# The last 4 MB of expert weights by column halves, and the final norm's weight, root and stores dealt out anew

## The chip, the core and the metric

The kernel runs on one core of a Trainium2 chip. The metric is the device time of one execution in microseconds; of several runs the median is given. Times inside the execution are counted from the start of the profiled span.

## What is computed

One layer of a decoder trunk on 256 tokens of width 1024 in float32: a norm, one wide projection, three mixing branches (attention, a recurrent mixer, a pooling mixer), their gated sum through an output matrix, then a mixture of 32 experts (each token takes two), and a final norm. What matters here is the end:

```python
# an expert: w1, w3 of 1024 x 512, w2 of 512 x 1024
(jax.nn.silu(xb @ w1[e]) * (xb @ w3[e])) @ w2[e]
...
out = jax.ops.segment_sum(y, tok_s, num_segments=T)
...
x = x + hier_moe(...)
# final norm
y = xf * lax.rsqrt(jnp.mean(xf * xf, axis=-1, keepdims=True) + RMS_EPS)
return (y * g.astype(jnp.float32)).astype(x.dtype)
```

## The kernel before

The program is written by hand for each engine: a block per engine with its own instruction order, and semaphores between them. The first part computes the trunk; then the experts go by in eight groups of four (a quad). SyncE issues every weight transfer from one queue, in order. A quad has three TensorE groups: w1 and w3 for its four experts at once, each expert in its own strip of 32 columns of the array with its up to 32 tokens (L947), then, after ScalarE's SiLU, VectorE's product and a transpose, w2 (L972). The result, 128 rows of 1024, is copied from PSUM banks 5 and 6 to `y_rows` and scattered to the tokens by a matmul with a selection matrix `selT`, which adds into PSUM banks 0 to 3 (bank 2t + half holds 128 tokens t and 512 columns half). These banks hold x and the sum of all experts.

The change concerns the last quad and what follows.

- SyncE (L416 to L432): the last quad's w2 is fetched as four parts of 1 MB with k = 0 and 1 (semaphore `last_in[0]`), four of 512 KB with k = 2 (`last_in[1]`) and four of 512 KB with k = 3 (`last_in[2]`); k counts the 128-row pieces of w2's 512 rows. Then it waits for the results and issues three stores: the first 128 tokens whole, the second 128 by halves of the columns.
- TensorE (`last_down_group`, L991, and L1042 to L1048): for each k in turn both column halves for the four experts; a wait for `last_in` ahead of k = 0, 2 and 3; then, half by half, the copied `y_rows` (`last_y0` by VectorE, L1711, `last_y1` by ScalarE, L1245) are scattered, four matmuls that each raise `scattered`. A float32 matmul is two passes in the trace.
- ScalarE (L1268 to L1284): for each scattered bank a square with a sum over its columns; after the first half a small instruction with the norm's epsilon, after the second the root (L1278). Then it scales the columns 512 to 1023 of both token blocks.
- VectorE (L1722 to L1734): four products of a PSUM bank with the norm's weight `final_b` (L1726), reciprocals of the roots (L1730), and the scaling of columns 0 to 511 (L1733).
- GpSimd builds constants and masks at the start, copies blocks at L497, fetches the norm's weight (L499) and broadcasts it to all partitions (L501); that is its last work.

Of the kernel before, what the change touches and what calls it, by code (L numbers as in the profile page):

```python
# [12 lines left out]
P = 128  # L13
T = 256
# [87 lines left out]
def trunk_and_experts(nc, x, head, trunk, shared, exp_w1, exp_w3, exp_w2, final_norm_g, out):  # L102
    with ExitStack() as ctx:
# [77 lines left out]
        def chunks(ap):  # L181
# [68 lines left out]
        last_in = [ctx.enter_context(nc.semaphore(f"last_in{n}")) for n in range(3)]  # L250
# [10 lines left out]
                "fssq fbias froot frstd_ok scaled_ok outd_ok outa_ok last_half last_y0 last_y1 first_done "  # L261
# [64 lines left out]
        def matrix_at(j, d, c, e):  # L326

            if d == 0 and c == 1:
                return single_place[4 + e], single_in[4 + e], 16
            if d == 0 and c == 2 and e == 0:  # L330
                return early_place, early_in, 16
            place, arrived, count = pair_at(j, d, 2 * c + e // 2)
            return place[:, e % 2 * PIECE:(e % 2 + 1) * PIECE], arrived, count

# [12 lines left out]
        def _(sp):  # L347
# [73 lines left out]
            for k in (2, 3):  # L421
                for e in range(QUAD):
                    part_dma(sp, pair_at(pairs, 1, 5)[0][:, (k - 2) * PIECE:(k - 1) * PIECE], last_in[k - 1], 2, last + e,
                             k, k + 1, e)
            sp.wait_ge(s["outd_ok"], 1)
            sp.wait_ge(s["outa_ok"], 1)
            sp.dma_start(out[0, 0:P, :], out_sb[:, 0, :]).then_inc(s["out_done"], 16)
            sp.wait_ge(s["outd_ok"], 2)
            sp.dma_start(out[0, P:T, 0:512], out_sb[:, 1, 0:512]).then_inc(s["out_done"], 16)
            sp.wait_ge(s["outa_ok"], 2)  # L430
# [5 lines left out]
        def _(g):  # L436
# [64 lines left out]
            nc.gpsimd.partition_broadcast(final_b[:], final_b[0:1, :]).then_inc(s["bcastf_ok"], 1)  # L501

        @block.tensor
        def _(pe):
# [439 lines left out]
            def strip(e):  # L944
                return slice(CAP * e, CAP * (e + 1))
# [45 lines left out]
            def last_down_group(j):  # L991
                pe.wait_ge(last_in[0], 64)
                for k in range(HC):
                    if k >= 2:
                        pe.wait_ge(last_in[k - 1], 64)
                    for n in range(2):
                        for e in range(QUAD):
                            if k < 2:
                                w = pair_at(j, 1, 4)[0].rearrange("p (e k n c) -> p e k n c", e=QUAD, k=2, n=2)[:, e, k, n, :]
                            else:  # L1000
                                w = pair_at(j, 1, 5)[0].rearrange("p (k e n c) -> p k e n c", k=2, e=QUAD, n=2)[
                                    :, k - 2, e, n, :]
                            mm = pe.matmul(ps[strip(e), 5 + n, :], hidT[:, k, strip(e)], w,
                                           start=(k == 0), stop=(k == HC - 1))
                        if k == HC - 1:
                            mm.then_inc(s["last_half"], 1)

            def quad(j, d, b, more):
# [23 lines left out]
                if more:  # L1032
                    pe.wait_ge(s["xga_ok"], i + 1)
                    pe.wait_ge(s["xgb_ok"], i + 1)
                    down_group(j, d)
                    pe.wait_ge(s["y_ok"], i * 2 + 2)
                    for t in range(TT):
                        for half in range(2):
                            pe.matmul(ps[:, 2 * t + half, :], selT[b][:, t * P:(t + 1) * P],  # L1039
                                      y_rows[:, half * 512:(half + 1) * 512], start=False, stop=False, skip_group_check=True)  # L1040
                else:
                    last_down_group(j)  # L1042
                    for half in range(2):
                        pe.wait_ge(s[f"last_y{half}"], 1)
                        for t in range(TT):
                            pe.matmul(ps[:, 2 * t + half, :], selT[b][:, t * P:(t + 1) * P],
                                      y_rows[:, half * 512:(half + 1) * 512], start=False, stop=True,
                                      skip_group_check=True).then_inc(s["scattered"], 1)  # L1048
# [13 lines left out]
        def _(a):  # L1062
# [165 lines left out]

            def load_silu_table(count):
                a.wait_ge(s["table_ok"], count)  # L1230
                a.activation(small[:, 59:60], small[:, 4:5], ACT.Silu).then_inc(s["table_ok"], 1)

            def quad(j, d, b, more):
# [3 lines left out]
                if more:  # L1237
                    gathered_copy(1 - b, i * 2 + 1, 6)
                    a.wait_ge(s["group_done"], i * 3 + 3)
                    a.activation(y_rows[:, 512:1024], ps[:, 6, :], ACT.Copy).then_inc(s["y_ok"], 1)  # L1240
                else:
                    a.wait_ge(s["hid_ok"], i + 1)
                    a.activation(small[:, 58:59], small[:, 4:5], ACT.Sqrt)
                    a.wait_ge(s["last_half"], 2)
                    a.activation(y_rows[:, 512:1024], ps[:, 6, :], ACT.Copy).then_inc(s["last_y1"], 1)  # L1245
# [22 lines left out]
            for n, (half, t) in enumerate(((0, 0), (0, 1), (1, 0), (1, 1))):  # L1268
                a.wait_ge(s["scattered"], n + 1)
                a.activation(scratch[:], ps[:, 2 * t + half, :], ACT.Square,  # L1270
                             accum_out=final_sq[:, t, half:half + 1]).then_inc(s["fssq"], 1)
                need("fssq", n + 1)
                if half == 0:
                    a.activation(small[:, 16 + t:17 + t], final_sq[:, t, 0:1], ACT.Identity, scale=1.0 / D,
                                 bias=small[:, 4:5]).then_inc(s["fbias"], 1)
                else:
                    need("fbias", t + 1)
                    a.activation(small[:, 18 + t:19 + t], final_sq[:, t, 1:2], ACT.Sqrt, scale=1.0 / D,  # L1278
                                 bias=small[:, 16 + t:17 + t]).then_inc(s["froot"], 1)
            for t in range(TT):  # L1280
                need("frstd_ok", t + 1)
                need("scaled_ok", 2 * t + 2)
                a.activation(out_sb[:, t, 512:1024], out_sb[:, t, 512:1024], ACT.Copy,
                             scale=final_rstd[:, t:t + 1]).then_inc(s["outa_ok"], 1)  # L1284
# [3 lines left out]
        def _(v):  # L1288
# [434 lines left out]
            for n, (half, t) in enumerate(((0, 0), (0, 1), (1, 0), (1, 1))):  # L1723
                v.wait_ge(s["scattered"], n + 1)
                need("fssq", n + 1)
                v.tensor_tensor(out_sb[:, t, half * 512:(half + 1) * 512], ps[:, 2 * t + half, :],  # L1726
                                final_b[:, half * 512:(half + 1) * 512], ALU.mult).then_inc(s["scaled_ok"], 1)
            for t in range(TT):
# [3 lines left out]
                need("scaled_ok", 4)  # L1732
                v.tensor_scalar(out_sb[:, t, 0:512], out_sb[:, t, 0:512], final_rstd[:, t:t + 1], None,  # L1733
                                ALU.mult).then_inc(s["outd_ok"], 1)  # L1734
# [64 lines left out]
```

## Time and profile before

| | us |
|---|---|
| median of 3 runs | 798.8 (798.04 to 800.63) |
| the profiled execution | 801.39 |
| its span | 799.7 |

| engine | busy us | share of the span |
|---|---|---|
| TensorE matmul | 630.5 | 79% |
| TensorE weight load | 388.2 | 49% |
| VectorE | 177.9 | 22% |
| ScalarE | 110.0 | 14% |
| GpSimd | 29.5 | 4% |

The profile is of one execution. Busy time counts the instructions that do work; a matmul's end is modelled. In the chain each piece is followed back from the last instruction to what released it. The granted clock is the share of TensorE's full clock that it was given: 1.00 is 2.4 GHz and 0.50 is 1.2 GHz.

### The profile page before, as it was taken

The page shows a single profiled execution, that of the slowest core. Times are in us where ns is not written, and L with a number is a line of the kernel's source. Part 1 is how long each engine was busy: PE and PEld are TensorE (multiplying, and loading weights), DVE is VectorE, ACT ScalarE, POOL GpSimd, SP SyncE. Part 2 cuts the span into 40 slices and gives each one's busy share as a digit, 9 for nine tenths or more (in the row PEclk, how much of TensorE's full clock was granted, in tenths as well). Part 3 has the DMA queues.
Part 4 walks back from the last instruction along what each step waited for, and adds up shares of the span by engine and source line. Part 5 has one row for each costly group of instructions (what it writes and reads, how often), then busy time and mean ns, then how long its engine had stood idle before and what let it go on. Part 6 is the DMA issues. An engine that isn't in the chain of part 4 may idle for free.

```text
span 799.7 us, 10444 instructions
## 1 busy us (share of the span) xinstructions
PE 630.5 (79%) x4583; PEld 388.2 (49%) x4583; DVE 177.9 (22%) x359; ACT 110.0 (14%) x239; POOL 29.5 (4%) x78
## 2 busy tenths in 40 slices
PE   7999999999999999999937647647647656566464
PEld 6888866988888888473403113113113112122111
DVE  1648457560100334144101001001001001000002
ACT  2313051251001120132000000000000000000002
POOL 3800000010000000000000000000000000000000
PEclk9999999999999999999978869879878978978978
DMA  9834320042324359759999999999999999999993
GB/s 368 364 118 183 121 106 2 4 160 106 106 106 149 135 193 420 312 217 374 433 440 422 438 425 435 428 434 431 433 431 433 433 429 434 425 439 426 434 409 141
DMA packets 15444, 245.85 MB, mean 307 GB/s; under 512 B 1712, under 2 KB 1712, under 8 KB 6064
## 3 DMA queue, kind: packets, MB, share of 16 engines
q1 hardware_dynamic: 15376, 245.32, 73.7%
q8 instruction: 29, 0.48, 0.2%
q14 instruction: 7, 0.06, 0.0%
q0 software_dynamic: 32, 0.00, 0.0%
HBM read 244.26 MB, written 1.05 MB: 307 GB/s over the span
## 4 chain that ended last, share of the span: by engine, by line
PE 58%; DMA 37%; SPq 2%; DVE 1%; issue 1%; ACT 0%; ACTq 0%; DVEq 0%
DMA ring<-in_exp_w_dram 35%; PE ps L528 26%; PE ps L954 9%; PE ps L987 4%; PE ps L856 3%; PE ps L652 2%; SPq L342 2%; DMA ring<-in_trunk_dram 2%; PE ps L677 1%; PE ps L679 1%; PE ps L666 1%; PE ps L626 1%; PE ps L968 1%; PE ps L935 1%; SPq L375 0%
## 5 line engine op out<-in xcount | busy, mean ns | idle before, releaser
L954 PE MATMUL ps<-ring,xg 128*32 128x512 f32 x512 | 134.2, 715 | 61.5 <-DMA arena<-in_exp_w_dram 61.5
L528 PE MATMUL ps<-hT,ring 128*128 128x256 f32 x704 | 154.0, 380 | 0.1
L528 PEld LDWEIGHTS ps<-hT,ring 128*128 128x128 f32 x704 | 133.4, 190 | 19.7 <-issue 1.3
L954 PE MATMUL ps<-late,xg 128*32 128x512 f32 x224 | 62.0, 716 | 47.8 <-DMA ring<-in_exp_w_dram 47.8
L954 PEld LDWEIGHTS ps<-ring,xg 128*32 128x32 f32 x512 | 31.2, 128 | 115.6 <-DMA arena<-in_exp_w_dram 67.6
L987 PE MATMUL ps<-ring,hidT 128*32 128x512 f32 x192 | 55.4, 743 | 16.3 <-DMA arena<-in_exp_w_dram 16.3
L954 PE MATMUL ps<-arena,xg 128*32 128x512 f32 x224 | 65.2, 748 | 0.0
L1700 DVE TENSOR_TENSOR hid<-silu,ps 128x512 f32<-128x512 f32 x8 | 5.5, 687 | 257.4 <-PE ps L954 257.4
L954 PEld LDWEIGHTS ps<-late,xg 128*32 128x32 f32 x224 | 15.3, 128 | 93.0 <-issue 73.6
L987 PE MATMUL ps<-late,hidT 128*32 128x512 f32 x96 | 27.0, 726 | 16.4 <-DMA ring<-in_exp_w_dram 16.4
L987 PE MATMUL ps<-arena,hidT 128*32 128x512 f32 x152 | 35.5, 699 | 0.9 <-DVE hidT L1705 0.9
L1039 PE MATMUL ps<-y_rows,selT 128*128 128x512 f32 x56 | 25.9, 605 | 5.7 <-DVE y_rows L1708 5.7
L987 PEld LDWEIGHTS ps<-ring,hidT 128*32 128x32 f32 x192 | 12.6, 133 | 35.8 <-issue 18.9
L856 PE MATMUL ps<-ring,gm 128*128 128x512 f32 (+1 forms) x80 | 28.2, 508 | 0.0
L1226 ACT ACTIVATE xg<-ps,shared_sb 128x128 f32<-128x128 f32 x28 | 8.0, 368 | 141.7 <-PE ps L924 141.7
L924 PE MATMUL ps<-selp,gm 128*128 128x128 f32 x224 | 26.2, 275 | 0.0
L924 PEld LDWEIGHTS ps<-selp,gm 128*128 128x128 f32 x224 | 25.6, 192 | 0.0
L1708 DVE COPY y_rows<-ps 128x512 f32<-128x512 f32 x7 | 4.8, 692 | 90.7 <-PE ps L987 90.7
L987 PEld LDWEIGHTS ps<-late,hidT 128*32 128x32 f32 x96 | 7.0, 131 | 33.9 <-issue 33.9
L1236 ACT ACTIVATE silu<-ps 128x512 f32<-128x512 f32 x8 | 4.8, 595 | 121.0 <-PE ps L954 121.0
L1039 PEld LDWEIGHTS ps<-y_rows,selT 128*128 128x128 f32 x56 | 10.1, 189 | 22.1 <-DVE y_rows L1708 12.1
L856 PEld LDWEIGHTS ps<-ring,gm 128*128 128x128 f32 x80 | 15.0, 190 | 11.7 <-issue 11.0
(338 smaller groups left out, 752.1 us busy)
## 6 DMA issues: line engine op xcount, KB each, us to landing
ring<-in_exp_w_dram SPq DMA_DIRECT2D x20, 4096.0 KB, 24.2
arena<-in_exp_w_dram SPq DMA_DIRECT2D x10, 4096.0 KB, 28.4
ring<-in_trunk_dram SPq DMA_DIRECT2D x18, 2048.0 KB, 8.4
late<-in_exp_w_dram SPq DMA_DIRECT2D x9, 4096.0 KB, 19.7
ring<-in_exp_w_dram SPq DMA_DIRECT2D x4, 2048.0 KB, 10.4
arena<-in_exp_w_dram SPq DMA_DIRECT2D x3, 2048.0 KB, 10.0
arena<-in_exp_w_dram SPq DMA_DIRECT2D x8, 512.0 KB, 11.7
late<-in_exp_w_dram SPq DMA_DIRECT2D x8, 512.0 KB, 6.7
```

The costliest lines, as they stand in the source:

```text
L342: sp.dma_start(place[:, at * n:(at + 1) * n].rearrange("p (k c) -> p k c", k=k1 - k0), expert_rows(kind, e)[:, k0:k1, :]).then_inc(arrived ...
L528: mm = pe.matmul(b[:, i * T:(i + 1) * T], w[:, k, (c0 + i) * P:(c0 + i + 1) * P], rhs[:, k, :], start=(k == 0), stop=(k == nk - 1))
L626: return pe.matmul(bank(f"sc{n}")[:, m * T:(m + 1) * T], (bt, kt)[m][rows, h // 2, c * P:(c + 1) * P], ar[rows, h // 2, c, :, :].rearrange ...
L652: mm = pe.matmul(b, hT[:, k, t * P:(t + 1) * P], w[:, k, :], start=(k == 0), stop=(k == KD - 1))
L666: mm = pe.matmul(b[rows, i * 64:(i + 1) * 64], sc[rows, n, 0, rows], tri[rows, n, :], start=True, stop=True)
L677: pe.matmul(b[rows, i * 64:(i + 1) * 64], triT[rows, n, :], triA[rows, n, :], start=True, stop=True)
L856: mm = pe.matmul(b[:, 0:cols], merged[:, k, t * P:(t + 1) * P], w[:, k, c0 % BW:c0 % BW + cols], start=(k == 0), stop=(k == KD - 1))
L924: mm = pe.matmul(ps[:, to, kk * P:(kk + 1) * P], xhat[:, t, k, :], selp[:, t, :, :].rearrange("p e c -> p (e c)"), start=(t == 0), stop=(t ...
L954: mm = pe.matmul(ps[strip(e), 4 + g, :], xg[b][:, k, strip(e)], w[:, k, :], start=(k == 0), stop=(k == KD - 1))
L987: mm = pe.matmul(ps[strip(e), 5 + n, :], hidT[:, k, strip(e)], w, start=(k == 0), stop=(k == HC - 1))
L1039: pe.matmul(ps[:, 2 * t + half, :], selT[b][:, t * P:(t + 1) * P], y_rows[:, half * 512:(half + 1) * 512], start=False, stop=False, skip_g ...
L1226: ins = a.activation(xg[b][:, k, :], ps[:, source, k * P:(k + 1) * P], ACT.Copy, scale=g2_rows[:, k:k + 1])
```

## The change

The transfers of the last 4 MB are cut by column halves: four of 512 KB with columns 0 to 511 of k = 2 and 3 (`last_in[1]`), four of 256 KB with the other columns of k = 2 (`last_in[2]`), four of 256 KB with those of k = 3 (`last_in[3]`). TensorE computes half 0 to its end first, scatters its first token block ahead of the wait for the last megabyte and the second behind that megabyte's matmuls, then half 1. ScalarE squares the first bank before it copies half 1 of `y_rows`.

In the norm, columns 512 to 1023 are multiplied with root and weight in one VectorE instruction straight from PSUM, for both token blocks. Columns 0 to 511 get the weight from VectorE as before, and the root from GpSimd for the first token block and from ScalarE for the second. ScalarE's queue stores what ScalarE has scaled; SyncE stores the first token block and then the rest of the second.

```diff
-        last_in = [ctx.enter_context(nc.semaphore(f"last_in{n}")) for n in range(3)]
+        last_in = [ctx.enter_context(nc.semaphore(f"last_in{n}")) for n in range(4)]
...
+        def last_rows(j):
+
+            return pair_at(j, 1, 5)[0].rearrange("p (n k e c) -> p n k e c", n=2, k=2, e=QUAD)
...
-            for k in (2, 3):
+            for number, (half, k0, k1) in enumerate(((0, 2, 4), (1, 2, 3), (1, 3, 4))):
                 for e in range(QUAD):
-                    part_dma(sp, pair_at(pairs, 1, 5)[0][:, (k - 2) * PIECE:(k - 1) * PIECE], last_in[k - 1], 2, last + e,
-                             k, k + 1, e)
+                    sp.dma_start(last_rows(pairs)[:, half, k0 - 2:k1 - 2, e, :],
+                                 expert_rows(2, last + e)[:, k0:k1, half * 512:(half + 1) * 512]).then_inc(last_in[number + 1], 16)
+            sp.wait_ge(s["outp_ok"], 1)
             sp.wait_ge(s["outd_ok"], 1)
-            sp.wait_ge(s["outa_ok"], 1)
             sp.dma_start(out[0, 0:P, :], out_sb[:, 0, :]).then_inc(s["out_done"], 16)
             sp.wait_ge(s["outd_ok"], 2)
-            sp.dma_start(out[0, P:T, 0:512], out_sb[:, 1, 0:512]).then_inc(s["out_done"], 16)
-            sp.wait_ge(s["outa_ok"], 2)
             sp.dma_start(out[0, P:T, 512:D], out_sb[:, 1, 512:D]).then_inc(s["out_done"], 16)
...
             nc.gpsimd.partition_broadcast(final_b[:], final_b[0:1, :]).then_inc(s["bcastf_ok"], 1)
+            g.wait_ge(s["scaled_ok"], 1)
+            g.wait_ge(s["frstd_ok"], 1)
+            nc.gpsimd.tensor_scalar(out_sb[:, 0, 0:512], out_sb[:, 0, 0:512], final_rstd[:, 0:1], None,
+                                    ALU.mult).then_inc(s["outp_ok"], 1)
...
+            def last_down(j, half, k):
+                for e in range(QUAD):
+                    if k < 2:
+                        w = pair_at(j, 1, 4)[0].rearrange("p (e k n c) -> p e k n c", e=QUAD, k=2, n=2)[:, e, k, half, :]
+                    else:
+                        w = last_rows(j)[:, half, k - 2, e, :]
+                    mm = pe.matmul(ps[strip(e), 5 + half, :], hidT[:, k, strip(e)], w, start=(k == 0), stop=(k == HC - 1))
+                if k == HC - 1:
+                    mm.then_inc(s["last_half"], 1)
+
+            def last_scatter(half, t, b):
+                pe.matmul(ps[:, 2 * t + half, :], selT[b][:, t * P:(t + 1) * P], y_rows[:, half * 512:(half + 1) * 512],
+                          start=False, stop=True, skip_group_check=True).then_inc(s["scattered"], 1)
...
+                    pe.wait_ge(last_in[0], 64)
+                    for k in range(2):
+                        for half in range(2):
+                            last_down(j, half, k)
+                    pe.wait_ge(last_in[1], 64)
+                    last_down(j, 0, 2)
+                    last_down(j, 0, 3)
+                    pe.wait_ge(last_in[2], 64)
+                    last_down(j, 1, 2)
+                    pe.wait_ge(s["last_y0"], 1)
+                    last_scatter(0, 0, b)
+                    pe.wait_ge(last_in[3], 64)
+                    last_down(j, 1, 3)
+                    last_scatter(0, 1, b)
+                    pe.wait_ge(s["last_y1"], 1)
+                    last_scatter(1, 0, b)
+                    last_scatter(1, 1, b)
...
+            def square(n, half, t):
+                a.wait_ge(s["scattered"], n + 1)
+                a.activation(scratch[:], ps[:, 2 * t + half, :], ACT.Square,
+                             accum_out=final_sq[:, t, half:half + 1]).then_inc(s["fssq"], 1)
...
                     a.activation(small[:, 58:59], small[:, 4:5], ACT.Sqrt)
+                    square(0, 0, 0)
                     a.wait_ge(s["last_half"], 2)
...
-            for t in range(TT):
-                need("frstd_ok", t + 1)
-                need("scaled_ok", 2 * t + 2)
-                a.activation(out_sb[:, t, 512:1024], out_sb[:, t, 512:1024], ACT.Copy,
-                             scale=final_rstd[:, t:t + 1]).then_inc(s["outa_ok"], 1)
+            square(1, 0, 1)
+            square(2, 1, 0)
+            square(3, 1, 1)
+            need("frstd_ok", 2)
+            need("scaled_ok", 2)
+            a.activation(out_sb[:, 1, 0:512], out_sb[:, 1, 0:512], ACT.Copy,
+                         scale=final_rstd[:, 1:2]).then_inc(s["outa_ok"], 1)
+            need("outa_ok", 1)
+            a.dma_start(out[0, P:T, 0:512], out_sb[:, 1, 0:512]).then_inc(s["out_done"], 16)
...
+            for t in range(TT):
+                v.wait_ge(s["scattered"], t + 1)
+                need("fssq", t + 1)
+                v.tensor_tensor(out_sb[:, t, 0:512], ps[:, 2 * t, :], final_b[:, 0:512], ALU.mult).then_inc(s["scaled_ok"], 1)
             for t in range(TT):
                 need("froot", t + 1)
                 v.reciprocal(final_rstd[:, t:t + 1], small[:, 18 + t:19 + t]).then_inc(s["frstd_ok"], 1)
                 need("frstd_ok", t + 1)
-                need("scaled_ok", 4)
-                v.tensor_scalar(out_sb[:, t, 0:512], out_sb[:, t, 0:512], final_rstd[:, t:t + 1], None,
-                                ALU.mult).then_inc(s["outd_ok"], 1)
+                v.scalar_tensor_tensor(out=out_sb[:, t, 512:D], in0=ps[:, 2 * t + 1, :], scalar=final_rstd[:, t:t + 1],
+                                       in1=final_b[:, 512:D], op0=ALU.mult, op1=ALU.mult).then_inc(s["outd_ok"], 1)
```

## Rows read from the trace of the kernel before

**Rows 1.** The page's head and its chain that ended last, by engine.

```profile
span 799.7 us, 10444 instructions
...
PE 58%; DMA 37%; SPq 2%; DVE 1%; issue 1%; ACT 0%; ACTq 0%; DVEq 0%
```

**Rows 2.** The chain in order of time, 784 to 800 us: start us, us, what.

```profile
785.54 2.48 PE ps L1003 x16
788.02 2.02 PE ps L1046 x2
...
792.89 0.68 ACT scratch L1270 x2
```

**Rows 3.** The timeline, 750 to 800 us: start us, us, engine, line, operation, idle before.

```profile
756.54 13.81 SPq L342 DMA_DIRECT2D ring<-in_exp_w_dram  x8
...
780.53 1.92 PE L1003 MATMUL ps<-ring,hidT 128*32 128x512 f32 x16
...
786.67 0.69 DVE L1711 COPY y_rows<-ps 128x512 f32<-128x512 f32 x1 [9.76 <-PE ps L1003]
...
788.07 0.60 ACT L1245 ACTIVATE y_rows<-ps 128x512 f32<-128x512 f32 x1 [12.45 <-PE ps L1003]
...
790.87 0.19 PEld L1046 LDWEIGHTS ps<-y_rows,selT 128*128 128x128 f32 x1 [0.24 <-issue]
...
791.30 0.19 PEld L1046 LDWEIGHTS ps<-y_rows,selT 128*128 128x128 f32 x1 [0.24 <-issue]
...
792.69 0.29 ACT L1278 ACTIVATE small<-final_sq,small 128x1 f32<-128x1 f32 x1
...
793.66 0.69 DVE L1726 TENSOR_TENSOR gm<-ps,final_b 128x512 f32<-128x512 f32 x1 [0.21 <-ACT scratch L1270]
...
794.87 0.16 DVE L1730 RECIPROCAL final_rstd<-small 128x1 f32<-128x1 f32 x1
...
795.25 0.34 SPq L427 DMA_DIRECT2D out_dram<-gm  x1
...
796.12 0.79 SPq L431 DMA_DIRECT2D out_dram<-gm  x1
```

**Rows 4.** Stretches near the end: busy us per engine, granted clock, DMA share, GB/s.

```profile
787.00:789.00 2.00, 2.00 (x10) 0.53 (x3) 0.37 (x1) 0.60 (x1) 0.00 (x0) 0.50 0.00 0
...
791.00:793.00 2.00, 1.75 (x5) 0.44 (x3) 1.51 (x3) 1.94 (x8) 0.00 (x0) 1.00 0.00 0
```

**Rows 5.** Stretches with loads of 4 KB rows and stores of 2 KB rows.

```profile
778.00:779.00 1.00, 1.00 (x16) 0.26 (x8) 0.00 (x0) 0.00 (x0) 0.00 (x0) 1.00 1.01 406
...
797.50:798.00 0.50, 0.00 (x0) 0.00 (x0) 0.00 (x0) 0.00 (x0) 0.00 (x0) 0.50 1.00 389
```

**Rows 6.** Single lines of GpSimd, its sequencer (POOLq) too: durations ns, first and last start.

```profile
L445 POOLq MODIFY_POOL_CONFIG  x2: 11/11/11, 1.2 to 1.3; - x2
...
L491 POOLq EVENT_SEMAPHORE  x1: 17/17/17, 39.4 to 39.4; - x1
...
L501 POOLq MODIFY_POOL_CONFIG  x2: 37/37/37, 170.2 to 170.2; - x2
```

**Rows 7.** GpSimd's timeline around both changes.

```profile
12.40 0.28 POOL L445 TENSOR_SCALAR_AFFINE_SELECT ident<-ident 128x128 f32<-128x128 f32 x1 [11.39 <-issue]
...
169.08 0.83 POOL L499 DMA_DIRECT2D final_b<-in_final_norm_g_dram  x1 [0.30 <-POOL arena L497]
179.78 1.30 POOL L501 PARTITION_BROADCAST final_b<-final_b  x1 [9.86 <-issue]
```

**Rows 8.** DMA issues, last group of the page: us to landing at the end.

```profile
final_b<-in_final_norm_g_dram POOLq DMA_DIRECT2D x1, 4.0 KB, 6.8
```

**Rows 9.** GpSimd's groups by shape: busy us, mean ns, idle before.

```profile
L497 POOL COPY arena<-arena 64x1024 f32<-64x1024 f32 x2 | 2.2, 1077 | 83.3 <-DVE arena L1490 83.2
...
L488 POOL TENSOR_SCALAR count_inv<-count_inv 128x16 f32<-128x16 f32 x4 | 1.4, 362 | 0.3
```

More of the change, by code:

```diff
@@ L260, in trunk_and_experts @@
                 "logw_ok exps_ok smax_ok exp_ok x2ssq x2bias eexp_in eexp_ok silu_ok "
-                "fssq fbias froot frstd_ok scaled_ok outd_ok outa_ok last_half last_y0 last_y1 first_done "
+                "fssq fbias froot frstd_ok scaled_ok outd_ok outa_ok outp_ok last_half last_y0 last_y1 first_done "
                 "dve kk_ok r_ok bt_ok kt_ok corner_ok triT_ok diag_ok ").split()
@@ L989, in down_group @@
                 mm.then_inc(s["group_done"], 1)
[L991 to L1006, printed above, removed]
+            def last_down(j, half, k):
[10 more added lines that the diff above has]
+                          start=False, stop=True, skip_group_check=True).then_inc(s["scattered"], 1)
             def quad(j, d, b, more):
@@ L1041, in quad @@
                 else:
-                    last_down_group(j)
-                    for half in range(2):
-                        pe.wait_ge(s[f"last_y{half}"], 1)
-                        for t in range(TT):
-                            pe.matmul(ps[:, 2 * t + half, :], selT[b][:, t * P:(t + 1) * P],
-                                      y_rows[:, half * 512:(half + 1) * 512], start=False, stop=True,
-                                      skip_group_check=True).then_inc(s["scattered"], 1)
+                    pe.wait_ge(last_in[0], 64)
[15 more added lines that the diff above has]
+                    last_scatter(1, 1, b)
             pe.wait_ge(s["selp_ok"], 1)
@@ L1227, in gathered_copy @@
                 ins.then_inc(s["xga_ok"], 1)
+            def square(n, half, t):
+                a.wait_ge(s["scattered"], n + 1)
+                a.activation(scratch[:], ps[:, 2 * t + half, :], ACT.Square,
+                             accum_out=final_sq[:, t, half:half + 1]).then_inc(s["fssq"], 1)
+                need("fssq", n + 1)
+                if half == 0:
+                    a.activation(small[:, 16 + t:17 + t], final_sq[:, t, 0:1], ACT.Identity, scale=1.0 / D,
+                                 bias=small[:, 4:5]).then_inc(s["fbias"], 1)
+                else:
+                    need("fbias", t + 1)
+                    a.activation(small[:, 18 + t:19 + t], final_sq[:, t, 1:2], ACT.Sqrt, scale=1.0 / D,
+                                 bias=small[:, 16 + t:17 + t]).then_inc(s["froot"], 1)
             def load_silu_table(count):
@@ L1267, in _ @@
             quad(pairs, 1, 1, False)
[L1268 to L1280, printed above, removed]
-                need("frstd_ok", t + 1)
-                need("scaled_ok", 2 * t + 2)
-                a.activation(out_sb[:, t, 512:1024], out_sb[:, t, 512:1024], ACT.Copy,
-                             scale=final_rstd[:, t:t + 1]).then_inc(s["outa_ok"], 1)
+            square(1, 0, 1)
[7 more added lines that the diff above has]
+            a.dma_start(out[0, P:T, 0:512], out_sb[:, 1, 0:512]).then_inc(s["out_done"], 16)
         @block.vector
@@ L1722, in _ @@
             need("bcastf_ok", 1)
[L1723 to L1727, printed above, removed]
+            for t in range(TT):
+                v.wait_ge(s["scattered"], t + 1)
+                need("fssq", t + 1)
+                v.tensor_tensor(out_sb[:, t, 0:512], ps[:, 2 * t, :], final_b[:, 0:512], ALU.mult).then_inc(s["scaled_ok"], 1)
             for t in range(TT):
```

## The prediction

> **What bounds the kernel now.** I read the page's head and its chain by engine first: of 799.7 us TensorE and the transfers it waits for hold 95% [rows 1]. The change touches only the end, so the chain in order of time, the timeline and the waits from 750 us on come next. What the reader should see there is a short serial tail behind the last weight bytes. The last 512 KB parts of the last four experts' third matrix land in order of their k; TensorE takes up k = 2 at 780.53 and gets k = 3 at 785.54 [rows 2, 3], so 2 MB take 5.0 us and the last row of weights is the end of the load. Behind it, in order: 16 matmul passes (2.48 us), the first scatter, whose two passes take 2.02 us, three more scatters, and the last square on ScalarE at 792.89 [rows 2]; the root (0.29 us), VectorE's product with the norm's weight at 793.66, the reciprocal, the scaling, and stores issued from 795.25 to 796.12 [rows 3]. From that last issue to the end of the span are 3.58 us. So 14.2 us lie behind the last bytes, and none of them is hidden.
>
> Two other readings matter. The granted clock is 0.50 between 787 and 789 us, that is 1.2 GHz, and 1.00, 2.4 GHz, after 791 [rows 4]; TensorE had stood still from 782.45 to 785.54 before it fell. At the high level one pass follows another after 0.43 us (790.87 to 791.30) [rows 3]. And GpSimd, which does nothing after 181 us in the old kernel, now gets an instruction on the final path; what it does before an instruction after a change of its code is in the rows on GpSimd [rows 6, 7].
>
> **The change part by part: loads.** The 4 MB keep their bytes, but rows shrink from 4 KB to 2 KB and eight transfers become twelve. The trace has no load with 2 KB rows. The nearest rows: 4 KB loads at 406 GB/s and stores with 2 KB rows at 389 GB/s [rows 5]. 4.19 MB take 10.3 us at one and 10.8 us at the other. I take +0.5 us for the last byte, half of that for the first half; ends 0 and +1.0 (twice the difference). Issuing is covered: eight issues on SP's queue took 13.8 us [rows 3] because the queue was full, and the last was out 15 us ahead of its landing; four more, at 0.34 to 0.79 us each for issues that aren't held up [rows 3], fit into that. Landings by this: half 0 complete at 780.7, half 1's k = 2 at 783.3, the last 1 MB at 786.0.
>
> **TensorE.** Half 0's k = 2 and 3 start at 780.7 and need the 1.92 us that 16 passes took there [rows 3]: 782.65. VectorE's copy of half 0 (0.69 us [rows 3]) ends at 783.4, beside half 1's k = 2 (783.35 to 784.2; its four column strips run together, so 8 passes are two steps of 0.43). The first scatter follows, its sum complete near 785.3; ScalarE squares it under the wait for the last megabyte. That wait, new, has nothing urgent behind it. From 786.0: k = 3 of half 1, two steps and 0.2 of draining, 787.05; ScalarE's copy 0.60 [rows 3], 787.7; beside it the scatter of half 0 for the second 128 tokens. Then the two scatters of half 1: sums complete at 788.85 and 789.7, where the old kernel's last square starts at 792.89: 3.1 us won. I take the high clock here, as TensorE now rests for about 1 us at a time and not for 3.1; at the low level the six steps from 786 to the third sum cost 0.42 us more each, 2.5 us, and eight up to the fourth 3.4 us.
>
> **Norm.** The first root is ready at 790.05 (square 0.68 [rows 2], root 0.29 [rows 3], with ScalarE's other squares ahead), the first reciprocal at 790.2. For the second tokens: square and root from 790.05, 791.05; reciprocal (0.16 [rows 3]) 791.2; then one VectorE instruction for weight and root, for which I take the 0.69 us of the product that also reads PSUM at 793.66 [rows 3]: 791.9. The old path had product, two reciprocals and two scalings there. ScalarE's scaling ends then too and its own queue stores. A first transfer from that queue isn't in the trace; I price its issue as SP's, 0.34 to 0.79 us.
>
> **GpSimd.** It scales the first tokens' half 0. 16 columns with the same operation took 0.36 us, 1024 columns of a copy 1.08 us [rows 9]; for 512 I take 0.9 us, ends 0.5 and 1.3. That is not what matters. Ahead of its first select stands MODIFY_POOL_CONFIG at 1.2, and the select starts at 12.40 us [rows 6, 7]: 11.1 us in which GpSimd waits for nothing shown. The kernel's selects, sums, iotas and scalings then follow without another. A second MODIFY_POOL_CONFIG stands at 170.2, directly ahead of the broadcast of the norm's weight, which starts at 179.78 [rows 6, 7], 9.6 us later; its 4 KB, issued at 169.08, had landed after 6.8 us, at 175.9 [rows 7, 8]. I read this as a change of GpSimd's code: one set holds the scaling, the other the broadcast. The new scaling comes after the broadcast, so it needs the first set again, a third change. Where does it fall? The second one stands ahead of the broadcast's own wait (170.2 against 175.9): one wait rides on the instruction, and the change goes ahead of it. But of two waits the second stands by itself: L491 is an instruction of its own at 39.4 [rows 6], while L490's rides on L492. The new scaling has two, first scaled_ok, then frstd_ok; so frstd_ok stands alone and holds the queue, and the change of code begins only when the first reciprocal is there, at 790.2. Price: 3.9 us (landing to start of the broadcast) if it runs only behind the wait it met; 9.6; 11.1. I take 9.6, the row of the one change amid the kernel; the 11.1 are of its start.
>
> The Trainium skill, "GPSIMD Engine Reference", section 2.1 "Instruction dispatch", says that GpSimd's kernels are loadable and that the first call to a freshly loaded one costs some 6 us more, without an instruction in the profile. The trace agrees on the unseen wait; its 9.6 and 11.1 us are longer. By the page's 6 us, as an estimate, the end would be 3.6 us earlier than my sum.
>
> **Sum.** 790.2 + 9.6 + 0.9 = 800.7. SP waits for this first: behind that wait stand both of its stores, 768 KB, with VectorE's halves, done at 790.9 and 791.9. From the first store's issue to the end 4.45 us passed for 1 MB (795.25 to 799.7); 256 KB are already gone by ScalarE's queue, at 389 GB/s 0.67 us, so 3.78. End 800.75 + 3.78 = 804.5, 4.8 us over the profiled span. That execution took 801.4 us, 1.7 around its span; the median of the runs is 798.8, to which the same difference gives **803.6 us**. Without the change of code on the path the last issues would come at 791.95, end 795.5: the change's 4.2 us of gain are spent on one wait. The two meet at a price of 4.8 us; below it the kernel is faster.
>
> **The rivals.** (1) The code of the scaling is still there, or its change runs ahead of both waits, hidden under the hundreds of microseconds in which GpSimd idles. For it: the second change did run ahead of a wait, and the trace shows no scaling after the broadcast. Against it: the lone second wait, and a change ahead of the first select only after the work before it. Then the halves do what they promise: 798.8 - 4.2 = 794.6 us, which is the other side. (2) The change of code is on the path but short. Both shown were made beside loads at full stream; at 790 us almost nothing moves, and the bound from 175.9 is 3.9. At 6.75 us, midway between 3.9 and 9.6, it gives 790.2 + 6.75 + 0.95 + 3.78 = 801.7 of span, 2.0 over: 800.8 us, no change that can be told. From 7.2 us on it is slower by more than 2.4 us. (By the 6 us of the Trainium skill's page, "GPSIMD Engine Reference", section 2.1, the estimate is 800.0 us.) (3) TensorE's clock falls all the same: 2.5 us on the first reciprocal, 806.1 us; with rival 1, 3.4 us, 798.0 us. (4) The halves land no earlier, because the last transfers share the queue: half 0 is then late by a megabyte, 2.6 us; its matmuls, half 1's k = 2 and the first scatter end at 786.9 instead of 785.1, and k = 3 starts 0.9 us after the last byte: 0.9 us on each of the sums above.
>
> **How the numbers follow.** Forecast, price 7.2 to 11.1 us at the high clock: 0.58. The same with the clock low: 0.06. Short change of code: 0.22. None on the path: 0.12; that with a low clock: 0.02. About 0.3%, 2.4 us, is what a measurement of this kernel can tell. Slower 0.58 + 0.06 = 0.64, same 0.22 + 0.02 = 0.24, faster 0.12. The range goes from 798.5 (a change of 4.5 us) to 806.5 (11.1 us, 805.1, and 1.4 us for late loads or part of a low clock); it leaves out rival 1 and the top of rival 3, under 2 in 10.
>
> **What would show it.** Right: MODIFY_POOL_CONFIG on GpSimd near 790 us, the scaling near 800, SP's wait for GpSimd last in the chain, the fourth scatter's end near 789.7, ScalarE's store landed long before. Wrong: no such instruction after 181 us, or one right behind the broadcast, and stores at 792; or a gap of 6 us or less ahead of the scaling; for the loads, a last landing after 787; for TensorE, a granted clock of 0.50 after 786.

## The result

| | before | changed |
|---|---|---|
| median of 8 runs, us | 799.4 (798.04 to 800.63) | 796.59 (795.39 to 798.2) |
| ratio, 95% interval | | 0.9971 (0.9961 to 0.998) |
| profiled execution, us | 801.39 | 796.61 |
| its span, us | 799.7 | 794.9 |

The changed kernel is faster by 0.29% (0.20 to 0.39%), some 2.3 us by the ratio (the medians lie 2.8 apart); the forecast was 803.6 us, slower, with a range from 798.5 to 806.5. The time lies below it, on the side of rival 1: the interval does not reach 1, so a gain is measured, though by its size it is about the 0.3% that the prediction set as its bound.

The page of the changed kernel, its head and its GpSimd group:

```profile
span 794.9 us, 10444 instructions
...
PE 59%; DMA 35%; SPq 3%; DVE 1%; issue 1%; ACT 0%; POOLq 0%; DVEq 0%
...
L506 POOL TENSOR_SCALAR gm<-gm,final_rstd 128x512 f32<-128x512 f32 x1 | 1.6, 1580 | 609.5 <-DVE final_rstd L1748 609.5
```

Its chain in order of time from the last bytes on (start us, us, what), which answers to [rows 2]:

```profile
784.42 1.07 PE ps L1003 x8
785.49 1.07 PE ps L1008 x2
...
786.58 0.70 ACT scratch L1244 x2
...
787.50 0.68 ACT scratch L1244 x2
...
788.20 0.30 ACT small L1252
...
788.53 0.17 DVE final_rstd L1748
```

The last megabyte is taken up at 784.42, 8 passes and the remaining scatters follow, and two squares, the root and the reciprocal end at 788.70. Before, 14.16 us passed from TensorE's start on the last bytes to the end of the span [rows 2, 3]; now 10.48 (784.42 to 794.9).

The timeline of the changed kernel (start us, us, engine, line, operation, idle before), which answers to [rows 3]:

```profile
781.17 0.69 DVE L1730 COPY y_rows<-ps 128x512 f32<-128x512 f32 x1 [5.63 <-PE ps L1003]
...
784.01 0.60 ACT L1244 ACTIVATE scratch<-ps 128x512 f32<-128x512 f32 x1 [9.77 <-PE ps L1008]
...
788.40 0.58 ACT L1244 ACTIVATE scratch<-ps 128x512 f32<-128x512 f32 x1
...
788.89 1.58 POOL L506 TENSOR_SCALAR gm<-gm,final_rstd 128x512 f32<-128x512 f32 x1 [609.53 <-DVE final_rstd L1748]
...
789.63 0.75 DVE L1750 SCALAR_TENSOR_TENSOR gm<-ps,final_rstd,final_b 128x512 f32<-128x512 f32 x1
790.38 0.42 ACTq L1303 DMA_DIRECT2D out_dram<-gm  x1
790.50 0.34 SPq L431 DMA_DIRECT2D out_dram<-gm  x1
790.88 0.43 SPq L433 DMA_DIRECT2D out_dram<-gm  x1
```

Half 0 is copied at 781.17 and its first block squared at 784.01, ahead of the last megabyte. The last square starts at 788.40. GpSimd's scaling starts 0.2 us after the end of the reciprocal that began at 788.53; no change of code is in between. The stores are issued from 790.38 to 790.88.

Stretches of the changed kernel (busy us of PE, PEld, DVE, ACT, POOL, then granted clock, DMA share, GB/s), which answer to [rows 4, 5]:

```profile
777.00:778.00 1.00, 1.00 (x16) 0.30 (x12) 0.00 (x0) 0.00 (x0) 0.00 (x0) 1.00 1.06 389
...
786.00:787.00 1.00, 1.00 (x4) 0.56 (x3) 0.00 (x0) 0.57 (x2) 0.00 (x0) 1.00 0.00 0
```

The clock is 1.00, 2.4 GHz, among the scatters, where it was 0.50 before. Loads with 2 KB rows run at 389 GB/s, where those with 4 KB rows had 406; in the microseconds beside these two it is 375 to 391 and 401 to 422.

Single lines of GpSimd in the changed kernel (durations ns, first and last start; POOLq is its sequencer), which answer to [rows 6]:

```profile
L503 POOLq MODIFY_POOL_CONFIG  x2: 37/37/37, 168.3 to 168.3; - x2
...
L505 POOLq EVENT_SEMAPHORE  x1: 17/17/17, 788.7 to 788.7; - x1
...
L506 POOLq MODIFY_POOL_CONFIG  x2: 129/129/129, 179.3 to 179.3; - x2
L506 POOL TENSOR_SCALAR gm<-gm,final_rstd x1: 1580/1580/1580, 788.9 to 788.9; 128x512 f32<-128x512 f32 x1
```

This is the row that decides. The third change of code is there, as forecast, but at 179.3 us, directly behind the broadcast in GpSimd's order and ahead of both waits of the scaling; the second wait, L505, ends at 788.7. The change of code lies under 609 us in which GpSimd has nothing to do.

### The profile page after: what moved, and what is told of

The parts are those of the page before. It is cut to its first block, busy times and chain, and to the rows that moved or that the text cites. A ratio compares the mean times of both kernels' runs of the same rounds, so it can differ in the third digit from the quotient of the medians.

```text
span 794.9 us, 10444 instructions
## 1 busy us (share of the span) xinstructions
PE 626.7 (79%) x4583; PEld 387.7 (49%) x4583; DVE 177.8 (22%) x357; ACT 109.2 (14%) x238; POOL 27.5 (3%) x79
## 4 chain that ended last, share of the span: by engine, by line
PE 59%; DMA 35%; SPq 3%; DVE 1%; issue 1%; ACT 0%; POOLq 0%; DVEq 0%
DMA ring<-in_exp_w_dram 34%; PE ps L534 26%; PE ps L960 9%; PE ps L993 4%; PE ps L862 3%; SPq L427 2%; PE ps L658 2%; PE ps L543 1%; PE ps L672 1%; PE ps L685 1%; PE ps L683 1%; PE ps L632 1%; PE ps L974 1%; PE ps L941 1%; SPq L379 1%
## 5 line engine op out<-in xcount | busy, mean ns | idle before, releaser
L534 PE MATMUL ps<-hT,ring 128*128 128x256 f32 x704 | 154.0, 380 | 0.1
L534 PEld LDWEIGHTS ps<-hT,ring 128*128 128x128 f32 x704 | 133.4, 190 | 19.7 <-issue 1.3
L993 PE MATMUL ps<-ring,hidT 128*32 128x512 f32 x192 | 52.4, 708 | 17.0 <-DMA arena<-in_exp_w_dram 17.0
L993 PE MATMUL ps<-arena,hidT 128*32 128x512 f32 x152 | 33.1, 664 | 0.9 <-DVE hidT L1724 0.9
L993 PEld LDWEIGHTS ps<-ring,hidT 128*32 128x32 f32 x192 | 12.1, 128 | 34.5 <-DMA arena<-in_exp_w_dram 17.5
L506 POOL TENSOR_SCALAR gm<-gm,final_rstd 128x512 f32<-128x512 f32 x1 | 1.6, 1580 | 609.5 <-DVE final_rstd L1748 609.5
L1042 PEld LDWEIGHTS ps<-y_rows,selT 128*128 128x128 f32 x56 | 10.1, 189 | 22.1 <-DVE y_rows L1727 12.1
```

Of the source, the lines that this page charges most:

```text
L534: mm = pe.matmul(b[:, i * T:(i + 1) * T], w[:, k, (c0 + i) * P:(c0 + i + 1) * P], rhs[:, k, :], start=(k == 0), stop=(k == nk - 1))
```

## The experiments

From every profiled execution three stretches were taken from the timeline and the page: A from the first issue of the last 8 MB (L342 in the old kernel, L346 in the changed one) to TensorE's start on the last part, B from there to the start of ScalarE's last square, C from that to the end of the span. Before, for instance: A = 785.54 - 754.74, B = 792.89 - 785.54, C = 799.7 - 792.89.

| run | A | B | C | B + C | ratio to before |
|---|---|---|---|---|---|
| before | 30.80 | 7.35 | 6.81 | 14.16 | |
| changed | 31.11 | 3.98 | 6.50 | 10.48 | 0.9971 (0.9961 to 0.998) |
| e1_loads | 31.47 | 3.98 | 6.72 | 10.70 | 0.9973 (0.9961 to 0.9984) |
| e2_norm | 31.29 | 7.39 | 6.42 | 13.81 | 0.9997 (0.9985 to 1.001) |
| e5_before_kept_busy | 30.30 | 5.77 | 6.78 | 12.55 | 0.9993 (0.9984 to 1.0002) |
| e6_before_again | 30.65 | 5.77 | 6.82 | 12.59 | one execution |
| e3_code_on_path | 30.50 | 3.98 | 13.33 | 17.31 | 1.0049 (1.0034 to 1.0065) |
| e9_memset_behind_wait | 31.35 | 3.99 | 13.31 | 17.30 | 1.004 (1.0024 to 1.0055) |
| e4_no_gpsimd | 31.61 | 3.98 | 6.02 | 10.00 | 0.9965 (0.9952 to 0.9979) |
| e7_stores_as_ready | 31.48 | 3.98 | 5.81 | 9.79 | 0.9955 (0.9941 to 0.9969) |
| e8_ready_no_gpsimd | 30.03 | 3.98 | 5.45 | 9.43 | 0.9955 (0.9942 to 0.9969) |
| e10_one_queue | 31.30 | 3.98 | 6.45 | 10.43 | 0.9961 (0.9948 to 0.9975) |
| e11_after_again | 31.41 | 3.98 | 6.46 | 10.44 | 0.9966 (0.9952 to 0.998) |

Of the 4.8 us between the two profiled spans, 3.7 lie in B and C, of which A takes 0.3 back. Another 1.4 lie ahead of A, which starts at 754.74 and 753.31; the old kernel's second profiled execution has 753.26 there, so those are not the change's.

### Which part carries the gain, and what the clock has to do with it

**e1_loads**, the changed kernel with the norm's end, the scalings and the stores put back:

```diff
-            sp.wait_ge(s["outp_ok"], 1)
             sp.wait_ge(s["outd_ok"], 1)
+            sp.wait_ge(s["outa_ok"], 1)
...
-            nc.gpsimd.tensor_scalar(out_sb[:, 0, 0:512], out_sb[:, 0, 0:512], final_rstd[:, 0:1], None,
-                                    ALU.mult).then_inc(s["outp_ok"], 1)
...
-                v.scalar_tensor_tensor(out=out_sb[:, t, 512:D], in0=ps[:, 2 * t + 1, :], scalar=final_rstd[:, t:t + 1],
-                                       in1=final_b[:, 512:D], op0=ALU.mult, op1=ALU.mult).then_inc(s["outd_ok"], 1)
+                need("scaled_ok", 4)
+                v.tensor_scalar(out_sb[:, t, 0:512], out_sb[:, t, 0:512], final_rstd[:, t:t + 1], None,
+                                ALU.mult).then_inc(s["outd_ok"], 1)
```

> The new loads and TensorE's new order alone; norm, scaling and stores as in the kernel before (ScalarE squares the first bank early, as in the changed kernel). Theory A (the gain is TensorE's, from the last bytes to the fourth scatter: 7.34 us in the profile before, 3.88 after, of which about 1.7 us are the low clock of before): 1.7 to 3.5 us faster than before, ratio 0.9956 to 0.9979, the same as the whole change within 0.5 us; the clock stays at 1.00 to the last scatter. Theory B (the norm's new dealing carries a third of it, 1.1 us as forecast): 1.1 us slower than the changed kernel.

Measured: 0.9973 (0.9961 to 0.9984), as much as the whole change; B is 3.98 as there, C 6.72.

**e2_norm**, the changed kernel with the loads, TensorE's order and the place of ScalarE's first square put back:

```diff
-            for number, (half, k0, k1) in enumerate(((0, 2, 4), (1, 2, 3), (1, 3, 4))):
+            for k in (2, 3):
...
-                    pe.wait_ge(last_in[1], 64)
-                    last_down(j, 0, 2)
...
+                    last_down_group(j)
...
-                    square(0, 0, 0)
...
+            square(0, 0, 0)
```

> The new norm, scaling and stores alone (GpSimd too); loads and TensorE's order as before. Theory A (from the fourth scatter to the end 6.86 us before, 6.64 after): 0.2 us faster than before, ratio 0.999 to 1.001. Theory B (as forecast): 1.1 us faster, ratio 0.9986. In both the granted clock falls to 0.50 behind k = 3 where it did before.

Measured: 0.9997 (0.9985 to 1.001), no change that can be told; C is 6.42 where before has 6.81. The 0.4 us are within the interval. The 0.9986 of theory B is just within it too, so the times alone don't rule B out; C does: it is 6.72 to 6.82 with the old end (before, e1, e5, e6) and 6.42 to 6.50 with the new one (changed, e2, e11), so the norm gains 0.2 to 0.4 us and not 1.1. With e1 this gives theory A in so far as the gain comes with the loads and the order behind them; how much of it is TensorE's own, the next run shows.

**e6_before_again**, the old kernel itself once more, without an edit:

> The kernel before, one more execution with its profile. A1: granted clock 0.50 for some 3 us behind the last bytes again, and 7.3 us from the last bytes to the fourth scatter. A2: clock 1.00 there and about 5.6 us. The time is that of before either way, 798 to 801 us.

Measured: 798.25 us and B = 5.77 instead of 7.35. The timeline and the stretches of this execution (as above):

```profile
783.91 1.92 PE L1003 MATMUL ps<-ring,hidT 128*32 128x512 f32 x16 [3.01 <-DMA ring<-in_exp_w_dram]
...
786.95 0.60 ACT L1270 ACTIVATE scratch<-ps 128x512 f32<-128x512 f32 x1 [0.45 <-PE ps L1046]
...
789.68 0.58 ACT L1270 ACTIVATE scratch<-ps 128x512 f32<-128x512 f32 x1
```

```profile
784.00:786.00 2.00, 2.00 (x17) 0.54 (x18) 0.69 (x1) 0.10 (x1) 0.00 (x0) 1.00 0.00 0
786.00:788.00 2.00, 2.00 (x5) 0.84 (x5) 0.23 (x1) 1.51 (x5) 0.00 (x0) 1.00 0.00 0
```

TensorE rests 3.01 us ahead of 783.91, and the clock stays at 1.00. The profiled execution before has nearly the same rest, 3.09 us, and there it fell to 0.50 [rows 4]:

```profile
785.54 2.48 PE L1003 MATMUL ps<-ring,hidT 128*32 128x512 f32 x16 [3.09 <-DMA ring<-in_exp_w_dram]
```

In e2, with the same order and 3.51 us of rest, it fell too. Its line and its stretches:

```profile
783.49 3.02 PE L1009 MATMUL ps<-ring,hidT 128*32 128x512 f32 x16 [3.51 <-DMA ring<-in_exp_w_dram]
```

```profile
784.00:786.00 2.00, 2.00 (x16) 0.28 (x8) 0.69 (x1) 0.00 (x0) 0.00 (x0) 0.54 0.00 0
786.00:788.00 2.00, 2.00 (x7) 0.81 (x4) 0.00 (x0) 0.60 (x1) 0.00 (x0) 0.60 0.00 0
```

So whether the clock falls there differs from one execution to another. Where it falls, it costs B 1.6 us (7.35 or 7.39 against 5.77).

At the high clock B goes from 5.77 here to 3.98 in the changed kernel, and the timelines split these 1.8 us in halves. From TensorE's start on the last bytes to the first square behind them 3.04 us pass here (783.91 to 786.95) and 2.16 there (784.42 to 786.58): eight passes less. From that square to the last one 2.73 us pass with four squares and 1.82 with three (788.40): ScalarE takes them one behind the other, some 0.9 us each, and one of them now lies ahead of the last megabyte. So half of the gain is a square's place in ScalarE's order; e1 has both halves and doesn't part them.

**e5_before_kept_busy**, the old kernel with TensorE kept at work ahead of k = 3:

```diff
+                    if k == 3:
+                        for _ in range(3):
+                            pe.matmul(ps[:, 7, :], selT[1][:, 0:P], pair_at(j, 1, 4)[0][:, 0:512], start=True, stop=True)
                     if k >= 2:
                         pe.wait_ge(last_in[k - 1], 64)
```

> The kernel before with three more matmuls of 128 x 512 into an unused PSUM bank ahead of the wait for k = 3, so that TensorE does not rest there; their sums are not used. If the rest of 3.1 us lets the clock fall in most executions (theory A1): the clock stays at 1.00 behind k = 3 and the time falls by 1.2 to 1.7 us, ratio 0.998 to 0.9985. If it falls in few (A2): ratio 0.9995 to 1.0005, and the gain of the change is a shorter path alone.

Measured: 0.9993 (0.9984 to 1.0002), between A1 and A2 and not certain; B is 5.77 and the clock 1.00 (the stretch around k = 3 and the first scatter):

```profile
784.00:786.00 2.00, 2.00 (x17) 0.56 (x10) 0.69 (x1) 0.26 (x1) 0.00 (x0) 1.00 0.00 0
```

By its middle the low clock costs the old kernel 0.6 us on average, by its interval 0 to 1.3, if the clock is all that the added matmuls change. The profile before was of an execution in which it fell.

### Where the change of GpSimd's code falls, and its price

**e3_code_on_path**, one more broadcast behind the waits:

```diff
             g.wait_ge(s["frstd_ok"], 1)
+            nc.gpsimd.partition_broadcast(flat_gm[:, 0:16], final_b[0:1, 0:16])
             nc.gpsimd.tensor_scalar(out_sb[:, 0, 0:512], out_sb[:, 0, 0:512], final_rstd[:, 0:1], None,
                                     ALU.mult).then_inc(s["outp_ok"], 1)
```

> The changed kernel, with one more broadcast (16 columns, into a free place) on GpSimd behind the wait for the first reciprocal, so that the change of code for the scaling can't come earlier than that: it puts on the path what the prediction had there. By the prediction's price of 9.6 us the scaling starts some 10 us after the reciprocal and the time is 9 to 11 us over the changed kernel, 806 to 808 us; by the 11.1 us of the first change 807 to 809; by the 3.9 us between landing and broadcast 801 to 802. The bare scaling, with VectorE at rest, takes 0.9 us if VectorE's work beside it made it 1.58 us in the changed kernel, and 1.58 us again if not.

Measured: 803.26 us, 1.0049 (1.0034 to 1.0065), slower. Its chain in order of time:

```profile
789.40 0.17 DVE final_rstd L1749
...
789.73 0.29 POOL gm L506
...
790.06 0.03 POOLq L507
790.09 7.21 issue
797.31 1.57 POOL gm L507
```

From MODIFY_POOL_CONFIG at 790.06 to the scaling 7.2 us pass in which no engine does anything for it. That is below the 9.6 taken and above the 3.9 of the lower bound, and the expected 806 to 808 us were missed by it. The scaling takes 1.57 us with VectorE at rest, as beside it.

**e9_memset_behind_wait**, an instruction that needs no other code takes the waits:

```diff
             g.wait_ge(s["frstd_ok"], 1)
+            nc.gpsimd.memset(flat_gm[:, 0:2], 0.0)
             nc.gpsimd.tensor_scalar(out_sb[:, 0, 0:512], out_sb[:, 0, 0:512], final_rstd[:, 0:1], None,
                                     ALU.mult).then_inc(s["outp_ok"], 1)
```

> The changed kernel with a memset of two columns (a free place) on GpSimd ahead of the scaling; the memset takes the scaling's two waits, and needs no other code. If the change of code stands ahead of the scaling and its own waits, but behind any instruction before it (theory C), it now comes at the first reciprocal as in the prediction: MODIFY_POOL_CONFIG near 789, the scaling 7.2 us behind it, the time 803 us, some 6.5 us over the changed kernel. If the change is made as soon as the old code has no more work (theory D), or if only the second broadcast of the other run caused the wait there: as the changed kernel, 796.5 us.

Measured: 802.74 us, 1.004 (1.0024 to 1.0055): theory C. GpSimd's lines and timeline in this run:

```profile
L507 POOLq MODIFY_POOL_CONFIG  x2: 11/11/11, 788.9 to 788.9; - x2
```

```profile
788.80 0.10 POOL L506 MEMSET gm<- 128x2 f32 x1 [609.35 <-DVE final_rstd L1749]
796.39 1.57 POOL L507 TENSOR_SCALAR gm<-gm,final_rstd 128x512 f32<-128x512 f32 x1 [7.49 <-issue]
```

The memset runs at 788.80 when the waits are over, the change of code follows at 788.9, and the scaling at 796.39, 7.4 us after. A memset of 0.1 us, put ahead of it, makes the changed kernel 0.7% slower. So the change of code stands directly ahead of the instruction that needs it together with that instruction's waits, both of them here, and behind whatever comes before.

### What ends the changed kernel

**e4_no_gpsimd**, VectorE does GpSimd's scaling:

```diff
-            nc.gpsimd.tensor_scalar(out_sb[:, 0, 0:512], out_sb[:, 0, 0:512], final_rstd[:, 0:1], None,
-                                    ALU.mult).then_inc(s["outp_ok"], 1)
...
                 need("frstd_ok", t + 1)
+                if t == 0:
+                    need("scaled_ok", 1)
+                    v.tensor_scalar(out_sb[:, 0, 0:512], out_sb[:, 0, 0:512], final_rstd[:, 0:1], None,
+                                    ALU.mult).then_inc(s["outp_ok"], 1)
```

> The changed kernel, with GpSimd's scaling given to VectorE (0.49 us, ahead of its first combined instruction), so that GpSimd needs no other code. If the scaling on GpSimd is worth something, this is slower by 0.3 to 0.5 us (VectorE's last result comes that much later); if its 1.58 us cost as much as they save, the same within 0.1%; if the change of code costs anything where it now lies, faster by more than that.

Measured: 0.9965 (0.9952 to 0.9979), not to be told from the changed kernel's 0.9971; C is 6.02 instead of 6.50. GpSimd's part buys nothing. VectorE's line for the same scaling:

```profile
789.71 0.49 DVE L1748 TENSOR_SCALAR gm<-gm,final_rstd 128x512 f32<-128x512 f32 x1
```

**e7_stores_as_ready**, the first tokens' store cut in two and ordered by when the halves are ready:

```diff
-            sp.wait_ge(s["outp_ok"], 1)
             sp.wait_ge(s["outd_ok"], 1)
-            sp.dma_start(out[0, 0:P, :], out_sb[:, 0, :]).then_inc(s["out_done"], 16)
+            sp.dma_start(out[0, 0:P, 512:D], out_sb[:, 0, 512:D]).then_inc(s["out_done"], 16)
             sp.wait_ge(s["outd_ok"], 2)
             sp.dma_start(out[0, P:T, 512:D], out_sb[:, 1, 512:D]).then_inc(s["out_done"], 16)
+            sp.wait_ge(s["outp_ok"], 1)
+            sp.dma_start(out[0, 0:P, 0:512], out_sb[:, 0, 0:512]).then_inc(s["out_done"], 16)
...
```

> The changed kernel with the first tokens stored in two halves, in the order in which they get ready: VectorE's half at once, GpSimd's last. If the 1 MB of stores behind GpSimd's scaling (issued from 790.4, moved by 793.95 in the changed kernel) is what ends it, 0.5 to 0.8 us faster than the changed kernel; if the latency of the last store alone does, the same.

Measured: 795.33 us, 0.9955 (0.9941 to 0.9969), and C = 5.81, 0.7 us less than in the changed kernel. Its timeline:

```profile
788.17 1.58 POOL L507 TENSOR_SCALAR gm<-gm,final_rstd 128x512 f32<-128x512 f32 x1 [608.57 <-DVE final_rstd L1749]
...
788.79 0.34 SPq L430 DMA_DIRECT2D out_dram<-gm  x1
...
789.66 0.40 ACTq L1304 DMA_DIRECT2D out_dram<-gm  x1
789.69 0.34 SPq L432 DMA_DIRECT2D out_dram<-gm  x1
790.07 0.43 SPq L434 DMA_DIRECT2D out_dram<-gm  x1
```

The first quarter is issued at 788.79, 0.9 us before ScalarE's, and the last at 790.07.

**e8_ready_no_gpsimd**, both together, with the quarters in the order in which VectorE makes them; the edits on GpSimd and VectorE are those of e4, and the stores are:

```diff
             sp.wait_ge(s["outp_ok"], 1)
+            sp.dma_start(out[0, 0:P, 0:512], out_sb[:, 0, 0:512]).then_inc(s["out_done"], 16)
             sp.wait_ge(s["outd_ok"], 1)
-            sp.dma_start(out[0, 0:P, :], out_sb[:, 0, :]).then_inc(s["out_done"], 16)
+            sp.dma_start(out[0, 0:P, 512:D], out_sb[:, 0, 512:D]).then_inc(s["out_done"], 16)
             sp.wait_ge(s["outd_ok"], 2)
             sp.dma_start(out[0, P:T, 512:D], out_sb[:, 1, 512:D]).then_inc(s["out_done"], 16)
...
```

> Both: no GpSimd, and every quarter stored when it is ready. 0.5 to 1.0 us faster than the changed kernel, 3 us faster than before (ratio 0.996), if the stores are what ends it.

Measured: 795.8 us, 0.9955 (0.9942 to 0.9969); C = 5.45, the shortest. Both versions beat the kernel before clearly and have lower medians than the changed kernel, but the intervals of their ratios overlap with its 0.9961 to 0.998; that they beat it is shown by C alone.

**e10_one_queue**, ScalarE's quarter stored by SP:

```diff
+            sp.wait_ge(s["outa_ok"], 1)
+            sp.dma_start(out[0, P:T, 0:512], out_sb[:, 1, 0:512]).then_inc(s["out_done"], 16)
...
-            need("outa_ok", 1)
-            a.dma_start(out[0, P:T, 0:512], out_sb[:, 1, 0:512]).then_inc(s["out_done"], 16)
```

> The changed kernel with ScalarE's quarter stored by SP, behind SP's two other stores. If ScalarE's queue saves an issue (0.4 us) and nothing else, 0.3 to 0.4 us slower than the changed kernel; if the stores' bytes bound the end, the same within 0.1%.

Measured: 0.9961 (0.9948 to 0.9975) and C = 6.45, the same as the changed kernel measured beside it:

**e11_after_again**, the changed kernel itself, without an edit:

> The changed kernel once more, beside the two others of this call: ratio to before 0.996 to 0.998. The granted clock stays at 1.00 from the last bytes to the fourth scatter, and 10.5 us pass from the last bytes to the end.

Measured: 796.1 us, 0.9966 (0.9952 to 0.998), B = 3.98, C = 6.46. ScalarE's queue saves nothing that shows.

## Why the prediction was wrong

The step that failed is this one: "so frstd_ok stands alone and holds the queue, and the change of code begins only when the first reciprocal is there, at 790.2". The second wait does stand by itself (L505 at 788.7), but the change of code is ahead of it too, at 179.3. I had read the rows right as far as they went: the change ahead of the broadcast's one wait [rows 6, 7] and the lone second wait at L491 [rows 6]. No row of the old kernel has both, and I took the lone wait to come first. The row that spoke for the other reading, 170.2 against 175.9, was given to rival 1 at 0.12. With a case that the trace doesn't show, and 9 us hanging on it, the two readings should have stood nearer to each other.

What hung on it went the forecast's way. With the change of code forced onto the path, the kernel is slower, by 0.49% and 0.40% (e3, e9), where the forecast's 803.6 against 798.8 are 0.60%. That these lie so close is partly luck: the price was taken 2.2 to 2.4 us too high and the gain beside it 1.4 to 1.9 too high, and the two misses for the most part cancel. Point by point:

- **Price of the change of code**: 9.6 us taken, 7.2 and 7.4 measured (e3, e9), within the bounds of 3.9 and 11.1. The Trainium skill's "GPSIMD Engine Reference", section 2.1, with some 6 us, is nearer than my 9.6; the runs decide, 1.2 to 1.4 us over the page.
- **Rival 1** had 794.6 us and a gain of 4.2; the ratio gives 2.3. Two terms were mis-sized. The first is the clock: the sum was made against one execution in which it had fallen, and 3.1 us of gain on TensorE hold for such executions only (7.35 to 3.98 here, 3.4). In e6 it had not, and B goes from 5.77 to 3.98, 1.8 us. The second is the end: 795.5 - 789.7 = 5.8 us from the fourth scatter was forecast, C is 6.50.
- **Why C gained 0.3 us and not 1.0**: GpSimd's scaling takes 1.58 us where I took 0.9 from a copy and a small scaling (ends 0.5 and 1.3, so outside them), and 1 MB of stores starts together at 790.4 to 790.9. Cutting the first store gives back 0.7 us of C, leaving out GpSimd 0.5 (e7, e4).
- **Loads**: +0.5 us for 2 KB rows was forecast; 389 against 406 GB/s are measured. A is 30.76 on average in the four executions with 4 KB rows and 31.14 in the nine with 2 KB rows, +0.4, but with 1.6 us between the nine and 1.0 between the four, so the size is not certain. The twelve issues took 20.4 us (755.11 to 775.55), one of them held up for 9.9, but the last was out 8.9 us ahead of TensorE's start at 784.42, so the issues are covered as forecast.
- **TensorE's order**: half 0 ahead, the new wait for the last megabyte without harm, the clock at 1.00 and B = 3.98 or 3.99 in every profiled execution of the new order; the forecast was 3.7 to the fourth scatter. This part carries the gain: with it and the loads alone the ratio is the whole change's (e1). Half of the 1.8 us is the square that ScalarE now has behind it, which the prediction has under the wait for the last megabyte but does not name as a gain of its own.
- **One instruction for weight and root**: 0.75 us (790.38 - 789.63), 0.69 taken.

Added up, as an estimate: 1.8 us from the new order (TensorE's and ScalarE's), 0.3 from the norm, some 0.6 on average from a clock that no longer falls (e5, 0 to 1.3), less 0.4 for the rows, are 2.3. The 0.6 and the 0.4 are as uncertain as they are large, so that the sum meets the ratio's 2.3 is no proof of its terms.

The 7.2 to 7.4 us lie where the prediction drew the border between its forecast (7.2 to 11.1) and rival 2, nearer to rival 2's 6.75 than to 9.6, but on a path that the change of code isn't on. Rival 3 did not happen in any profiled execution of the new order; rival 4 neither.

## What to carry to other kernels

An instruction on GpSimd that needs other code than the one before it cost 7 us here, and whether that is hidden depends on what stands directly ahead of it in GpSimd's order: let the instruction itself hold its waits, with nothing in between, and the change runs while GpSimd idles. Look in the sequencer's rows, not in the busy ones, for where it stands. And where a gain is summed against one profiled execution, ask first which of its terms (the clock's level behind a rest, here) another execution of the same kernel would not have.

## What was not expected of the hardware

The same order of work with nearly the same rest (3.09 and 3.01 us) left TensorE's clock at 0.50 in one execution and at 1.00 in another. The change of GpSimd's code took 7.2 and 7.4 us where only ScalarE's 256 KB were moved, 11.1 at the start of the kernel [rows 6, 7]; that the transfers beside it make the difference was not tried.

MODIFY_POOL_CONFIG alone does not cost these 11.1 us. It stands ahead of the first select in the changed kernel too (L447, at 1.4), and there the select starts at once:

```profile
1.49 0.29 POOL L447 TENSOR_SCALAR_AFFINE_SELECT ident<-ident 128x128 f32<-128x128 f32 x1 [0.49 <-POOL ident L446]
```

So it is in all seven profiled executions of kernels that end with the scaling on GpSimd, while in the six that end with the broadcast (before, e1, e4, e5, e6, e8) the first select starts at 12.1 to 13.3. It looks as if GpSimd keeps the code that the execution before it left; that is read from this split and was not tried by itself. The 11 us bought no time at the start: TensorE's piece of 7.17 us in the chain (L528 in the old kernel, L534 in the changed one) starts at 96.6 to 97.2 in the six and at 96.6 to 97.3 in the seven.

A scaling of 512 columns takes GpSimd 1.57 us with VectorE at rest and 1.58 beside it, three times VectorE's 0.49.
